# The scaling of y by the row factor moves from VectorE to GpSimd in both residual stages

**Profile.** The page is one execution under the profiler, slowest core; times in us unless marked ns, Lnnn a source line. Parts: engine busy times, 40 slices in busy tenths (PEclk is TensorE's granted clock), DMA queues, the critical chain, the costliest instruction groups (busy, mean ns, idle before and its releaser), DMA issues.

```text
span 2824.7 us, 48374 instructions
## 1 busy us (share of the span) xinstructions
PE 2761.6 (98%) x18594; PEld 2538.3 (90%) x18594; DVE 2124.2 (75%) x2699; ACT 1116.9 (40%) x1412; POOL 276.6 (10%) x444
## 2 busy tenths in 40 slices
PE   7999999999999999898999999999999999999998
PEld 7899999998899999767899999999978888888887
DVE  6788886665566653757877777777789888888886
ACT  6343333333333323444544444444444333333332
POOL 1000001333312100000000000000010000000000
PEclk9999999999999999999999999999999999999999
DMA  6444445566757554433344444444454443545353
GB/s 220 157 124 124 121 138 182 177 193 190 236 178 233 191 194 125 119 106 94 111 152 140 148 140 148 144 144 142 149 189 142 149 122 118 159 128 160 93 180 134
DMA packets 387959, 430.37 MB, mean 152 GB/s; under 512 B 13878, under 2 KB 300844, under 8 KB 385644
## 3 DMA queue, kind: packets, MB, share of 16 engines
q1 hardware_dynamic: 346088, 269.19, 32.1%
q0 software_dynamic: 41504, 159.26, 16.4%
q10 hardware_dynamic: 228, 0.06, 0.0%
HBM read 342.21 MB, written 86.25 MB: 152 GB/s over the span
## 4 chain that ended last, share of the span: by engine, by line
PE 87%; DVE 8%; issue 2%; DMA 2%; ACT 1%; DVEq 0%; SPq 0%; POOL 0%; ACTq 0%; POOLq 0%
PE gemm L2942 23%; PE aux L3052 5%; PE aux L3054 5%; PE aux L3053 5%; PE gemm L3052 5%; PE gemm L3054 5%; PE gemm L3053 5%; PE gemm L3640 3%; PE gemm L3642 3%; PE gemm L3641 3%; PE aux L3640 3%; PE aux L3642 3%; PE aux L3641 3%; PE aux L3098 2%; PE gemm L3028 1%
## 5 line engine op out<-in xcount | busy, mean ns | idle before, releaser
L2942 PE MATMUL gemm<-act_hi,w_hi 128*128 128x288 f32 x1712 | 384.0, 306 | 4.5 <-DVE act_lo L2408 3.0
L2942 PE MATMUL gemm<-act_hi,w_lo 128*128 128x288 f32 x1712 | 367.3, 296 | 0.0
L2942 PE MATMUL gemm<-act_lo,w_hi 128*128 128x288 f32 x1712 | 366.5, 296 | 0.0
L2942 PEld LDWEIGHTS gemm<-act_hi,w_hi 128*128 128x128 f32 x1712 | 274.0, 189 | 33.1 <-issue 21.4
L2942 PEld LDWEIGHTS gemm<-act_hi,w_lo 128*128 128x128 f32 x1712 | 276.1, 189 | 0.0
L2942 PEld LDWEIGHTS gemm<-act_lo,w_hi 128*128 128x128 f32 x1712 | 276.0, 189 | 0.0
L1712 ACT ACTIVATE w_hi<-w_raw 128x2048 fp32r<-128x2048 f32 x60 | 115.2, 1920 | 304.5 <-PE aux L3642 175.5
L2586 DVE TENSOR_TENSOR w_lo<-w_raw,w_hi 128x1024 fp32r<-128x1024 f32 x120 | 146.7, 1222 | 108.3 <-ACT w_hi L1635 108.3
L1823 DVE TENSOR_TENSOR w_lo<-w_raw,w_hi 128x2048 fp32r<-128x2048 f32 x63 | 144.1, 2287 | 42.7 <-ACT w_hi L1203 42.2
L3052 PE MATMUL aux<-act_hi,w_hi 128*128 128x288 f32 x528 | 155.4, 294 | 0.0
L3054 PE MATMUL aux<-act_hi,w_lo 128*128 128x288 f32 x528 | 155.4, 294 | 0.0
(11 more groups left out here) (533 smaller groups left out, 7741.4 us busy)
## 6 DMA issues: line engine op xcount, KB each, us to landing
w_raw<-in_w_mlp_up SPq DMA_DIRECT2D x120, 512.0 KB, 4.2
w_raw<-in_w_mlp_down SPq DMA_DIRECT2D x32, 1024.0 KB, 6.3
side_hi<-in_w_mlp_down SPq DMA_DIRECT2D x32, 1024.0 KB, 7.0
w_raw<-in_w_in SPq DMA_DIRECT2D x29, 1024.0 KB, 7.0
w_raw<-in_w_in SPq DMA_DIRECT2D x54, 512.0 KB, 4.1
w_raw<-in_w_out SPq DMA_DIRECT2D x16, 1024.0 KB, 6.1
u_sum_scratch<-u_sum POOLq DMA_DIRECT2D x32, 512.0 KB, 2.9
z_scratch<-z_out SPq DMA_DIRECT2D x56, 288.0 KB, 2.4
```

The lines of the kernel that those rows point to most:

```text
L2942: ins = M(out[half][:, 0:TH], w[b][:, cols], x[:, k, half * TH:(half + 1) * TH], start=first and n == 0, stop=last and n == 2)
```

**Starting point.**

- median of three runs: 2829.01 us (2828.05 to 2835.14)
- span of the profiled execution: 2824.7 us
- TensorE busy: 2761.6 us (98%)
- VectorE busy: 2124.2 us (75%)
- ScalarE busy: 1116.9 us (40%)
- GpSimd busy: 276.6 us (10%)
- TensorE's share of the chain that ended last: 87%

**Computes.**

```python
def rmsnorm(x, g):
    x32 = x.astype(F32)
    y = x32 * lax.rsqrt(jnp.mean(x32 * x32, axis=-1, keepdims=True) + EPS)
    return (y * g.astype(F32)).astype(x.dtype)

def decoder_layer(x, ...):
    ...
    x = x + rmsnorm(mix @ w_out, g_mix_post)
    x = x + rmsnorm(cross_attn(rmsnorm(x, g_mem_pre), mem_k, mem_v, w_mem_q, w_mem_o), g_mem_post)
    x = x + rmsnorm(sq_relu_mlp(rmsnorm(x, g_mlp_pre), w_up, w_down), g_mlp_post)
```

**Patch.** VectorE's `scale` goes away. GpSimd waits, in each stage, for the count that VectorE gives after chunk 0 and for both halves of the spread row factor, and then multiplies chunks 1 to 15 of `yT` in place, one instruction a chunk. VectorE's `add` of a chunk waits for that chunk's count as before.

```diff
             for c in range(4, RH):
                 part_load(c)
+
+            for k in range(2):
+                pool.wait_ge(n_t, k * KC + 1)
+                pool.wait_ge(n_bcs, 4 * k + 2)
+                for c in range(1, KC):
+                    nc.gpsimd.tensor_tensor(yT[:, c, :], yT[:, c, :], n_rt[:], ALU.mult).then_inc(n_t, 1)
 
             for n in range(UP_PLAIN):
...
-            def scale(c):
-                y = flat(yT[:, bass.ds(c, 1), :])
-                V.tensor_tensor(y, y, n_rt[:], ALU.mult).then_inc(n_t, 1)
-
...
                 add(k, 0, g_post)
-                dve.wait_ge(n_bcs, 4 * k + 2)
-                scale(1)
                 add(k, 1, g_post)
                 with dve.Fori(0, KC - 2) as c:
-                    scale(c + 2)
                     low(k, c, g_pre)
                     add(k, c + 2, g_post)
```

**After the run.** The kernel now needs 0.88% more time.

| | before | after |
|---|---|---|
| median of four runs (one more of the kernel before than above) | 2829.97 us | 2852.81 us (2850.85 to 2858.16) |
| ratio, 95% interval | | 1.0088 (1.0075 to 1.0100) |
| span of the profiled execution | 2824.7 us | 2856.6 us |

The kernel is slower by 22.8 us. The ratio is an estimate over the runs; the two medians alone give 1.0081.

What follows compares the result with a forecast made beforehand. TensorE's 2.16 us a chunk was taken to bind most of each residual stage. Turns add 12.5 us a stage, less 2 us absorbed, 21 us over two stages (2850 us), shaded for overlap to 2844 us, range 2822 to 2860 us.

Steps and rivals of the forecast that it cites:

- TensorE's 2.16 us a chunk: Residual stages: TensorE's chunks come 2.16 us apart and bind, except over the first four chunks (six in the second stage).
- VectorE's relief: Residual stages: fifteen multiplications of 0.67 us each leave VectorE, 10 us a stage.
- the multiplication at 1.5 us: GpSimd in the residual stages: one 576-column multiplication estimated at about 1.5 us from the rate of its memsets.
- the turns' cost at the last low part: End of each residual stage: 22.5 us of turns replace 10 us shed, so 12.5 us more before the last low part.
- 2 us of it be absorbed: Last chunk of each stage: TensorE arrives about 2 us after the low part ends, so 2 us are hidden.
- the 21 us of full turns: Both residual stages together: GpSimd and VectorE taking turns at on-chip memory cost 21 us, giving 2850 us.
- the chance of no turns: Residual stages: GpSimd and VectorE might not exclude each other; taking turns was held likelier, no separate chance given.
- the shading: Whole kernel: forecast lowered from 2850 us to 2844 us, with part of each operation's start and end overlapped.
- The side-by-side case: Residual stages: both engines run at once, gaining 0.6 us on each of the first ten chunks, 6 us, 2823 us.

**Why the prediction was right on the direction and the cause, and where its size was off.**

The main cause of the 22.8 us: GpSimd's multiplications and VectorE's operations with two operands in on-chip memory take turns, one for one. While GpSimd multiplies, each VectorE operation takes 1.95 us instead of 0.81 us. Fifteen such multiplications a stage put beside the kernel before, into a scratch tile whose contents VectorE does not use, stretched fifteen VectorE operations a stage to 1.7 us (the first to 1.58 us) and cost 30.3 us. The Trainium skill ("SBUF — State Buffer", section "SBUF: two separate sides") says that such a pair excludes each other, and only where GpSimd's operation reads; the traces agree on both, since 36 GpSimd fills a stage put there instead, which read nothing, cost nothing measurable (ratio 0.9992). It has the pair held for the whole instruction; here a turn of both took 1.88 us, 0.25 us less than the sum of 1.40 us for the multiplication before VectorE joined in and 0.73 us for a VectorE operation, so a part overlaps.

The prediction said that TensorE's 2.16 us a chunk binds most of the stage, so that VectorE's relief could bring little. Right: TensorE's pace in the changed kernel is the same 2.16 us once it leads, and that is also why the loss stays. GpSimd does all its multiplications at the head of the stage, while VectorE is at chunks 1 to 7. There the chunks come 3.77 us apart and TensorE starves; its granted clock, as a share of full speed, was 0.60 over that stretch of the first stage and 0.50, the 1.2 GHz level, in the second (0.69 and 0.70 over the shorter heads of the stages before). In the rest of the stage VectorE is faster than before, 1.47 us a chunk, but TensorE cannot follow at more than one chunk in 2.16 us.

It put the multiplication at 1.5 us, from the rate of GpSimd's small fills. The trace has 1.40 us for the first, close.

It took the turns' cost at the last low part, 12.5 us a stage, and let 2 us of it be absorbed there, as TensorE reaches that chunk 2 us after it is ready. This step was wrong in place. The loss of the first stage is settled at the low part of chunk 6: fourteen operations stretched by 1.15 us make 16.1 us, the wait for the first multiplication adds 1.5 us, and the eight scalings shed by then take off 8 times 0.67 us, 5.4 us: 12.2 us. Measured: 12.1 us. Almost nothing is absorbed, as in the kernel before TensorE reached chunk 6 at 1164.41 us, only 0.25 us after its low part had ended. In the second stage, 12.3 us longer, TensorE takes over one chunk earlier, 10.6 us late by the same sum (twelve operations, seven scalings), and its slower clock in the first matmuls adds the other 1.8 us; the low part of chunk 6 ended 0.3 us before TensorE came to it, so at full clock TensorE would have waited for it and lost nearly as much.

That its 12.5 us came so near is luck. At the last low part, where the prediction took it, the measured 16.1 and 1.5 us less 10 us for all fifteen scalings make 7.6 us, and 5.6 us with the 2 us absorbed: 11 us in both stages, an estimate from these numbers. The turn was put too dear (1.5 us, measured 1.15 us), and that made up for a loss settled earlier than it thought.

Holding GpSimd to one multiplication a chunk, with everything else as changed, brought the time to 2844.94 us, a loss of 16.3 us in place of 22.8 us. This shows that running ahead is part of the price: the turns are as many, but with TensorE taking over only at chunk 12 six more scalings have been saved, 4 us a stage. The rest is the turns and the 1.5 us wait for the first multiplication.

It shaded the 21 us of full turns to 15 us, 2850 us to 2844 us, for overlap and for the chance of no turns. The overlap is there, 0.25 us a pair, but the measured loss of 22.8 us lies above the full sum; the shading was the mis-sized term, 6 us. The side-by-side case, 2823 us, is ruled out.

**What to carry to other kernels.**

Before an elementwise operation goes from VectorE to GpSimd, look at what VectorE does meanwhile: if its operations read two operands from on-chip memory, and the moved one reads there as well, the two engines take turns, and here each operation moved took 0.67 us off VectorE and put 1.15 us on the operation beside it. In a trace this shows as longer VectorE operations without any idle time before them, so compare the mean length of an unchanged line, not the waits. A helper that runs ahead of its consumer takes its turns all at once; where the stage starts with the tensor engine hungry, that was the dearer place here: spread over the stage, the same turns cost 16.3 us instead of 22.8 us.

**What the runs showed beyond that.**

The turns are strict: behind the first multiplication, fourteen multiplications and fourteen VectorE operations alternate one for one, 1.88 us a pair, in both stages. When a multiplication had the same tile for both operands and wrote to another, a pair took 1.62 us; why was not tried.

The stretches in which TensorE starved can cost more than the wait. Windows of the first and the second stage of the kernel after, and of the first stage of the kernel with extra multiplications beside, show it (the stretch, its length, busy us of PE, PEld, DVE, ACT and POOL, then PEclk, the granted clock as a share of full speed, and what the DMA moved):
```profile
1153.00:1182.70 29.70, 17.36 (x110) 12.57 (x110) 28.20 (x19) 11.50 (x18) 27.27 (x15) 0.60 0.13 36
1341.00:1367.00 26.00, 12.94 (x78) 8.54 (x78) 24.50 (x17) 10.15 (x16) 24.06 (x14) 0.50 0.26 86
```
```profile
1149.00:1175.00 26.00, 12.24 (x70) 8.35 (x70) 25.93 (x18) 8.80 (x14) 23.23 (x15) 0.50 0.15 41
```
The chains of waits of the second stage of the kernel after, and of the first stage with extra multiplications beside, go on:
```profile
1367.06 1.81 PE gemm L2941 x6
...
1369.51 2.57 PE gemm L2941 x12
```
```profile
1175.22 1.81 PE gemm L2952 x6
1177.67 2.84 PE gemm L2952 x12
1180.89 1.78 PE gemm L2952 x12
```
With extra multiplications beside, TensorE, busy for 12.2 of 26 us, came out of the starved stretch at the 1.2 GHz level: its first six matmuls took 1.81 us where six took 1.05 us when TensorE took the chain over in the kernel before, and the next twelve 2.84 us where later ones take 1.78 us. With the sums of squares between them that is some 2 us, of the 15.6 us by which that stage is longer; the other 13.5 us are the stretched operations, up to the low part of chunk 4.
